# Final norm of a hybrid encoder trunk: the products shared between ScalarE, GpSimd and VectorE

### What is the reference?

```python
def _rmsnorm(x, g, eps=NORM_EPS):
    xf = x.astype(jnp.float32)
    y = xf * lax.rsqrt(jnp.mean(xf * xf, axis=-1, keepdims=True) + eps)
    return (y * g.astype(jnp.float32)).astype(x.dtype)
...
        x = x + _hier_moe(_rmsnorm(x, norm_ffn[l]), ...)
    return _rmsnorm(x, final_norm)
```

### Which lines change?

For tiles 0 to 2 the single VectorE product is split: ScalarE multiplies the tile by the reciprocal of the root (a Copy with a scale per partition), then GpSimd multiplies it by the norm's weights. VectorE keeps the sums, the small operations and the whole product of tile 3. In ScalarE's order the product of tile t-1 comes after the squares of tile t and before the root of tile t. The stores wait for GpSimd's products, the last one for VectorE's.

```diff
@@ SyncE
                 for t in range(T):
-                    sp.wait_ge(f_o, t + 1)
+                    sp.wait_ge(f_o if t < T - 1 else f_last, t + 1 if t < T - 1 else 1)
                     sp.dma_start(out[0, t * P:(t + 1) * P, :], x_sb[:, t, :]).then_inc(f_done, 16)
@@ GpSimd
                 for b in range(2):
                     pool.wait_ge(s_ys[b], 16 * (EXPERTS // 2))
+                pool.wait_ge(f_gain, 16)
+                for t in range(T - 1):
+                    pool.wait_ge(f_sc, t + 1)
+                    nc.gpsimd.tensor_tensor(x_sb[:, t, :], x_sb[:, t, :], final_gain, ALU.mult).then_inc(f_o, 1)
@@ ScalarE
                     nc.scalar.activation(junk, x_sb[:, t, :], ACT.Square, accum_out=ss[:, t:t + 1]).then_inc(f_ss, 1)
+                    if t:
+                        act.wait_ge(f_ri, t)
+                        nc.scalar.activation(x_sb[:, t - 1, :], x_sb[:, t - 1, :], ACT.Copy, scale=ss[:, t - 1:t]
+                                             ).then_inc(f_sc, 1)
                     act.wait_ge(f_ms, t + 1)
                     nc.scalar.activation(ss[:, t:t + 1], ss[:, t:t + 1], ACT.Sqrt).then_inc(f_sq, 1)
@@ VectorE
                 def scale(t):
                     dve.wait_ge(f_sq, t + 1)
-                    do.after(nc.vector.reciprocal(ss[:, t:t + 1], ss[:, t:t + 1]))
-                    if t == 0:
+                    nc.vector.reciprocal(ss[:, t:t + 1], ss[:, t:t + 1]).then_inc(f_ri, 1)
+                    if t == T - 1:
+                        dve.wait_ge(f_ri, T)
                         dve.wait_ge(f_gain, 16)
-                    nc.vector.scalar_tensor_tensor(x_sb[:, t, :], x_sb[:, t, :], ss[:, t:t + 1], final_gain,
-                                                   ALU.mult, ALU.mult).then_inc(f_o, 1)
+                        nc.vector.scalar_tensor_tensor(x_sb[:, t, :], x_sb[:, t, :], ss[:, t:t + 1], final_gain,
+                                                       ALU.mult, ALU.mult).then_inc(f_last, 1)
```

More of the change, by code:

```diff
@@ L1727, in trunk @@
             f_ld = [[sem(f"f_ld{ch}{t}") for t in range(T)] for ch in range(2)]
-            f_x, f_ss, f_ms, f_sq, f_o, f_done, f_gain = (
-                sem("f_" + n) for n in ("x", "ss", "ms", "sq", "o", "done", "gain"))
+            f_x, f_ss, f_ms, f_sq, f_o, f_done, f_gain, f_ri, f_sc, f_last = (
+                sem("f_" + n) for n in ("x", "ss", "ms", "sq", "o", "done", "gain", "root", "scaled", "last"))
             END = EXPERTS - DEEP
```

### What does the profiler show before the change?

One profiled execution on the slowest core, in us unless ns is written; L12 is line 12 of the kernel. 1 busy time (PEld: TensorE's weight loads), 2 busy tenths in 40 slices (PEclk: granted clock), 3 DMA queues, 4 the chain that ended last, 5 costly groups with the idle time before them and its releaser, 6 DMA issues. The chain is left out here.

```text
span 1421.6 us, 15483 instructions
## 1 busy us (share of the span) xinstructions
PE 1225.6 (86%) x6254; PEld 829.3 (58%) x6254; DVE 528.0 (37%) x951; ACT 387.5 (27%) x638; POOL 95.2 (7%) x121
## 2 busy tenths in 40 slices
PE   6999999999999988999998864997877859977782
PEld 5887997897687766888886542333332213333230
DVE  4333444667857387345364534110010001010004
ACT  5222232235433332243253221121111102111112
POOL 1000000000000000000000003111111011111100
PEclk9999999999999999999999986999999988999996
DMA  7322213112123212423322059999999999999994
GB/s 263 116 80 84 75 60 108 71 60 83 45 68 111 88 64 77 165 89 104 118 90 85 5 221 355 335 407 412 410 415 413 418 414 369 406 414 413 411 384 184
DMA packets 50600, 301.66 MB, mean 212 GB/s; under 512 B 8984, under 2 KB 9384, under 8 KB 20450
## 3 DMA queue, kind: packets, MB, share of 16 engines
q1 hardware_dynamic: 41778, 281.06, 51.2%
q0 software_dynamic: 8224, 17.52, 3.8%
q10 hardware_dynamic: 528, 2.10, 0.4%
HBM read 296.77 MB, written 12.93 MB: 218 GB/s over the span
## 5 line engine op out<-in xcount | busy, mean ns | idle before, releaser
L1770 PE MATMUL e_u<-w_raw,xT 128*64 128x512 f32 x1056 | 241.3, 602 | 60.3 <-DMA w_raw<-in_w 56.9
L1770 PEld LDWEIGHTS e_u<-w_raw,xT 128*64 128x64 f32 x1056 | 80.6, 138 | 215.7 <-issue 211.6
L2063 DVE SCALAR_TENSOR_TENSOR tn<-tn,e_u 64x512 f32<-64x512 f32 x32 | 21.7, 679 | 419.4 <-ACT tn L1994 419.4
L286 DVE TENSOR_TENSOR s_lo<-s_raw,s_hi 128x2048 fp32r<-128x2048 f32 (+1 forms) x68 | 138.5, 2037 | 42.7 <-ACT s_hi L281 41.8
L281 ACT CAST s_hi<-s_raw 128x2048 fp32r<-128x2048 f32 (+1 forms) x68 | 115.8, 1703 | 104.5 <-PE pz L529 34.7
L1780 PE MATMUL e_y<-w_raw,hidT 128*64 128x512 f32 x528 | 124.5, 615 | 15.5 <-ACT hidT L1989 15.0
L513 PE MATMUL pz<-hT_hi,s_hi 128*128 128x512 f32 x256 | 103.6, 405 | 11.7 <-DVE s_lo L286 11.7
L1984 ACT COPY xT<-e_x 128x512 f32<-128x512 f32 x32 | 18.8, 586 | 318.4 <-PE e_x L1755 318.4
L497 PE MATMUL pz<-hT_hi,s_hi 128*128 128x512 f32 x256 | 102.8, 402 | 0.0
L513 PE MATMUL pz<-hT_lo,s_hi 128*128 128x512 f32 x256 | 100.9, 394 | 0.0
L513 PE MATMUL pz<-hT_hi,s_lo 128*128 128x512 f32 x256 | 100.9, 394 | 0.0
(11 more groups left out here) (355 smaller groups left out, 1914.7 us busy)
## 6 DMA issues: line engine op xcount, KB each, us to landing
w_raw<-in_w SPq DMA_DIRECT2D x198, 1024.0 KB, 27.1
s_raw<-in_w_mix SPq DMA_DIRECT2D x30, 1024.0 KB
s_raw<-in_w_gb SPq DMA_DIRECT2D x32, 768.0 KB
s_raw<-in_w_out_pieces SPq DMA_DIRECT2D x4, 1024.0 KB
w_raw<-ys_scratch SPq DMA_DIRECT2D x8, 512.0 KB, 7.8
x_sb<-in_x SPq DMA_DIRECT2D x4, 512.0 KB, 4.6
rel_bias<-in_rel_tiles POOLq DMA_DIRECT2D x8, 256.0 KB, 3.0
decay<-in_decay POOLq DMA_DIRECT2D x8, 256.0 KB, 4.6
```

Of the source, the lines that this page charges most:

```text
L286: nc.vector.tensor_tensor(w_lo[n % 2][:, 0:w], w_raw[n % 2][:, 0:w], w_hi[n % 2][:, 0:w].bitcast(F32), ALU.subtract).then_inc(w_split, 1)
L1770: m = nc.tensor.matmul(ps_u[o][lo:lo + FIRST, :], xT[b][:, k * FIRST:(k + 1) * FIRST], raw[j][:, kk * FF:(kk + 1) * FF], start=k == 0, sto ...
L2063: nc.vector.scalar_tensor_tensor(tn[:], tn[:], 1.0, ps_u[b][0:FIRST, :], ALU.add, ALU.mult).then_inc(s_hm, 1)
```

### What were the times without the change?

| | before |
|---|---|
| time, median of 3 (range) | 1422.15 us (1420.71 to 1425.05) |
| the profiled execution: time, span | 1423.21 us, 1421.6 us |
| busy in the span: PE, DVE, ACT, POOL | 86%, 37%, 27%, 7% |
| last expert result on its way to DRAM | 1394.78 us |
| the pieces' first loads issued | 1397.19 us |
| VectorE's first sum, last product (starts) | 1400.77 us, 1417.26 us |

### What happened to the run time?

New time over old: 1.0061, so slower.

The changed kernel takes 1430.29 us (median; 1428.95 to 1432.96), the kernel before 1421.43 us over all its runs beside it (1418.33 to 1425.05). The ratio is 1.0061 with a 95% interval of 1.0048 to 1.0074: slower by 8.7 us, 6.8 to 10.5. The profiled execution took 1430.44 us, its span 1428.5 us.

A forecast was written before the change was run, and what follows sets the result against it. The prediction took the end to be bound by a tile-after-tile chain through VectorE and ScalarE. It added 1 to 3 us without contention and about 2 us for GpSimd-VectorE hold-up, forecasting 1426.0 us, range 1422.5 to 1430.0.

The forecast's parts named there:

- 0.5 us net: Last tile: root and last VectorE product come 0.85 us later; with the gain, 0.5 us after the old end of 1418.54.
- about 2 us in the likeliest case: GpSimd's products beside VectorE's 1.28 us sums: hold-up costs VectorE up to each of three products' length; about 2 us counted.
- The store term: At the end, tiles 2 and 3 stored almost together, where one store alone lands in 2.8 us: perhaps 1 us more.
- strongest way to slower: Every GpSimd product stops VectorE for its whole 2 us or more, three times: adds 6 to 7 us, 1429 us.
- the 1 to 3 us that the prediction itself had added for the rest: End of kernel without contention: later root and last product, GpSimd's tile 2 product, close stores; 1 to 3 us later.
- "no change": Whole kernel: 1426.0 us, at the upper edge of 0.3%; chance within 0.3% 0.50, faster 0.04.
- near even odds: Whole kernel: chance of slower 0.46, against 0.50 within 0.3% and 0.04 faster.

### Why was the prediction wrong?

The main cause of the loss of 8.7 us is GpSimd, in two ways: its products keep VectorE from working, and its drain at the end of the block, 6.5 us long, moved from idle time to the end of the kernel. With GpSimd's three products left out and all else of the change in place, the kernel took 1421.26 us, the same as before (ratio 0.9996, 0.9984 to 1.0009).

Below, the stretch is the time from the end of tile 0's second sum to the end of the span. Point by point, the prediction said:

- *Taking three products of 1.28 us from VectorE frees only about 0.3 us, since they ran beside ScalarE's squares.* Right. With GpSimd out, the four tiles' sums end 0.18 us sooner (11.70 us after tile 0's sums, 11.88 before). The 3.8 us of products were not on the path: VectorE now waits 1.14 us per tile for the squares.
- *ScalarE's multiplication of tile 2 puts the root and the last product off by 0.85 us, 0.5 us net.* Right in kind: the last product starts 0.62 us later after the sums, and the net with GpSimd out is 0.44 us (18.59 against 18.15).
- *GpSimd's product takes 1.0 to 2.9 us.* Right: 2.34 to 2.46 us.
- *If either engine holds the other up, each product may cost VectorE up to its own length; about 2 us in the likeliest case.* This term was mis-sized. Three VectorE instructions were held up, two sums by 1.96 us each and the last product by 1.89, which is 5.8 us; the sums alone end 3.74 us later. With GpSimd writing for nearly as long (2.2 us a tile) but reading nothing, all of them took 1.28 us. The rule in the Trainium skill, "SBUF — State Buffer", section "Who interferes with whom", that a VectorE instruction with two SBUF inputs contends with a GpSimd one that reads SBUF, and not with one that only writes it, agrees with both runs. The same page's section "SBUF: two separate sides" says that of such a pair the one that starts first keeps the shared ports for its whole instruction and the other fully blocks. That agrees but for about 0.2 us: each held instruction lost 1.89 to 1.96 of the 2.09 to 2.16 us that it ran beside the product. The prediction cited the contention and still allowed for about a third of what it cost, 2 us of 5.8.
- *Tiles 2 and 3 are stored almost together, perhaps 1 us more, and the last store ends the kernel.* The store term was too large: the last store took 2.85 us to land, 2.61 before. And a term was missing. The text ahead of the prediction says that nothing but sums, products and stores is left to run in this stretch, but GpSimd's drain runs there too, and it came to set the end. It ends 6.55 us after GpSimd's last product, 2.4 us after the point where the store would have ended the kernel. Letting GpSimd wait for the last product in the kernel before, without any work for it, cost 3.7 us by itself; draining GpSimd ahead of its products took 2.40 us off the stretch.

The two costs overlap at the very end. The store's path carries the hold-up of the last product (1.89 us), but the drain, which starts from GpSimd's product and not from VectorE's, ends later still. So the loss of 8.88 us in the stretch can be read along GpSimd's path: 3.74 us because the sums end late, and 5.14 us more because squares, multiplication, GpSimd's product and the drain in a row take 11.41 us from the end of the sums, where the way through VectorE's product and the store took 6.27 before. With memsets in place of the products 4.11 us came back (stretch 22.92), with the drain moved ahead of them 2.40 us (24.63), and with no GpSimd work at all 8.44 us (18.59): more than the two by themselves, because either cost hides part of the other.

The prediction also named a strongest way to slower, a full hold-up by each of three products, at 1429 us. That was the right mechanism for VectorE. That it came so near to the measured 1430.29 us is in part luck: it left out the 1 to 3 us that the prediction itself had added for the rest, and at the end the drain and not the third hold-up set the time. A forecast of "no change" and a range that ended at 1430.0 were too low for a mechanism with near even odds whose price the prediction had counted from rows.

Open: what GpSimd does in those 6.5 us. The runs show that it is paid once, that it needs no arithmetic before it, and that it can be paid early. The trace of the kernel before has a pointer that no experiment followed up: of GpSimd's drains, those with no DMA issue of its own since the drain before took 0.04 to 0.24 us, one after 1 issue 0.13, one after 24 issues 2.02, and this one, after 79, 6.52. That is about 0.08 us per issue, so the time probably goes with the number of DMA transfers that GpSimd had issued, although in the kernel whose drain was made late all of them had landed over 20 us before it began. No run changed their number. Open too is whether VectorE was held up by the reads of GpSimd's product or by something else that sets it apart from a memset; the page's rule says the reads.

### What carries over to other kernels?

Before giving an engine its first work near the end of a kernel, look at what that engine does between its last instruction and the barrier, also in records that do not count as busy: 6.5 us of drain that cost nothing in idle time became 2.4 us of the stretch here. Handing a product from VectorE to GpSimd is no gain beside VectorE instructions with two SBUF inputs: each product of 2.4 us took about 1.9 us of VectorE's time, more than the 1.28 us that VectorE needed for the product. And a product that runs beside another engine's longer step is not on the path; take it away and VectorE waits instead.

### What did the runs show of the hardware?

- A GpSimd multiplication of 128 x 1024 float32 with two SBUF inputs took 2.34 to 2.46 us, and a VectorE instruction with two SBUF inputs that started during it took 3.17 to 3.25 us instead of 1.28; one that was already running when it started kept its 1.28. GpSimd memsets (1.27 us for 1400 columns, 0.95 for 1024) left VectorE's times unchanged.
- GpSimd's drain after the last block's work took 6.52 us in the four kernels in which it ran alone, and ended 6.55 us after GpSimd's last instruction in the two in which that overlapped it. A second drain, after one had run, ended 0.08 us behind the last product. Earlier drains of the same kernel took 2.02 us after 24 DMA issues by GpSimd and 0.04 to 0.24 us after one or none.
- ScalarE's multiplication by a scale per partition (128 x 1024 float32) took 1.13 us and did not slow VectorE's sums beside it.
